# Down product of a feed-forward layer: seven block products in place of eight, with block sums made by GpSimd

### What does this kernel compute?

```python
    mix = jnp.concatenate([y_a, y_b, y_c, y_d], axis=-1) @ w_out
    x = x + gt1 * mix

    h2 = _rmsnorm(x, g_ffn) * (1 + sc2) + sh2
    g = h2 @ f_w_gate
    u = h2 @ f_w_up
    gconv, new_fconv = _causal_dwconv(g, f_conv, f_conv_w, f_conv_b)
    x = x + gt2 * ((jax.nn.silu(gconv) * u) @ f_w_down)
...
y_prompt = _rmsnorm(xp, g_final)
y_sample = _rmsnorm(xs, g_final)
```

### What does the change do?

The down product of a span is made as one level of the Winograd form of Strassen's product. The span's tiles are taken in pairs (3, 3 and 2 pairs), the 22 hidden blocks as 11 pairs, and the 1024 columns as two halves, so that seven products of 11 steps replace eight; the single tile of the sample streams is multiplied plainly beside them in the last span. Products are collected in six PSUM banks (seven and eight in the last span), and ScalarE and VectorE copy and add them out into three buffers. The sums of the weight blocks are made by GpSimd in the mixers, a sixteenth for each of 16 tiles, and kept in HBM; those of the activations by GpSimd in the gate and up stage. Gating and residual of most tiles move from VectorE to GpSimd. Down steps are written out without loops, with three operand slots and five raw slots.

The core of the diff (the new down step and the new GpSimd work; bookkeeping of buffers and semaphores is cut):

```diff
+D1, D2, D6, D5, D7, D3, D4, DX = range(1, 9)
+STRAIGHT = (D1, D6, D7, D4)
+MID_OF = {D1: "a11", D2: "a12", D6: "s2", D5: "s1", D7: "s3", D3: "s4", D4: "a22"}
+NRING, NRAWS = 3, 5
...
+        pairs = [3, 3, 2]
+        def products_of(s):
+            if s < LAST:
+                return [(which, k) for which in (D1, D2, D6, D5, D7, D3, D4) for k in range(QF)]
+            return ([(which, k) for which in (D1, D2, D6, D5) for k in range(QF)] +
+                    [(which, k) for k in range(QF) for which in (D7, DX)] +
+                    [(which, k) for which in (D3, D4) for k in range(QF)])
...
+            def terms(n, outs, last_step, parts):
+                slot = n % NRING
+                for lhs, rhs, s_ready in parts:
+                    if s_ready:
+                        pe.wait_ge(s_ready[0], s_ready[1])
+                    for i, b, begins in outs:
+                        last = t.matmul(flat_bank(b), lhs[slot][:, i * P:(i + 1) * P], rhs[slot], skip_group_check=True,
+                                        start=begins and lhs is a_hi and rhs is b_hi, stop=last_step and lhs is a_lo)
                 return last
...
+            def weights_high(s, n):
...
+                    act.wait_ge(s_used, base[s] + n - NRING + 1)
+                act.wait_ge(s_braw[n % NRAWS], weights_landed(s, n))
+                a_.activation(b_hi[n % NRING], b_raw[n % NRAWS], ACT.Copy).then_inc(s_dhi, 1)
...
+            def mid_sums(s, q):
...
+                pool.wait_ge(s_mid, s * KF + 2 * q + 2)
+                if n:
+                    pool.wait_ge(s_mst_sums, 16 * n)
...
+                g.tensor_tensor(s1, a21, a22, ALU.add).then_inc(s_msum, 1)
+                pool.wait_ge(s_msum, 4 * n + 1)
+                g.tensor_tensor(s2, s1, a11, ALU.subtract).then_inc(s_msum, 1)
+                g.tensor_tensor(a21, a11, a21, ALU.subtract).then_inc(s_msum, 1)
+                pool.wait_ge(s_msum, 4 * n + 3)
+                g.tensor_tensor(s4, a12, s2, ALU.subtract).then_inc(s_msum, 1)
```

```diff
 def mixers(...):
+            def load_down_weights(i):
+                if i:
+                    sp.wait_ge(E["down_sums_stored"], 16 * 4 * sum(len(sum_pieces(n)) for n in range(i)))
...
+            def store_down_sums(i):
+                sp.wait_ge(E["down_sums_made"], 4 * (i + 1))
...
+            def sum_down_weights(i):
+                b11, b12, b21, b22 = (w[:] for w in ws)
+                pool.wait_ge(E["down_raw_loaded"], 16 * 4 * sum(PIECES_OF_SET[:i + 1]))
+                g.tensor_tensor(b11, b12, b11, ALU.subtract).then_inc(E["down_sums_made"], 1)
+                g.tensor_tensor(b12, b22, b12, ALU.subtract).then_inc(E["down_sums_made"], 1)
+                pool.wait_ge(E["down_sums_made"], 4 * i + 2)
+                g.tensor_tensor(b22, b22, b11, ALU.subtract).then_inc(E["down_sums_made"], 1)
+                pool.wait_ge(E["down_sums_made"], 4 * i + 3)
+                g.tensor_tensor(b21, b21, b22, ALU.subtract).then_inc(E["down_sums_made"], 1)
...
                 if i + 1 < NT:
                     prepare_rows(i + 1)
+                sum_down_weights(i)
                 pool.wait_ge(E["yb_var"], i + 1)
                 g.tensor_tensor(rsb[:], var[:], c["minus_half"][:], ALU.pow).then_inc(E["rstd_b"], 1)
```

More of the change, by code:

```diff
@@ L2979, in feed_forward_tiles @@
     tile("tap", [P, 4])
-    for name in ("mean", "rstd"):
-        tile(name, [P, 2])
-    tile("ss", [P, 4])
+    sb("f_small", [P, 24])
     with ExitStack() as overlaid:
@@ L2989, in feed_forward_tiles @@
     tile("mid_raw", [P, HALF], n=2)
+    tile("far", [P, 3, 512])
+    tile("ss", [P, 2 * (NT + 1)])
+    tile("mean", [P, NT + 1])
+    tile("rstd", [P, NT + 1])
     return F
@@ new lines, in feed_forward, with end_of, alone_part, mids_at @@
+        down = [products_of(s) for s in range(NSP)]
+        base = [sum(len(down[r]) for r in range(s)) for s in range(NSP + 1)]
+        def end_of(s, which):
+            return down[s].index((which, QF - 1))
+        def alone_part(s, which):
+            return {D1: (0, "le"), D2: (0, "lo"), D3: (1, "lo"), DX: (1, "le")}.get(which) if s == LAST else None
+        def mids_at(s):
+            w, h = spans[s][2], pairs[s] * P
+            return {"a11": 0, "s3": h, "le": 2 * h, "a12": w, "a22": w + h, "lo": w + 2 * h, "s1": 2 * w, "s2": 2 * w + h,
+                    "s4": 2 * w + 2 * h}
@@ new lines, in mid_pieces, with mid_width, mids_landed @@
+        def mid_pieces(s, which):
+            at, h, other = mids_at(s), pairs[s] * P, alone_part(s, which)
+            if which == DX:
+                return [(at["le"], 0, P)]
+            return [(at[MID_OF[which]], 0, h)] + ([(at[other[1]], h, P)] if other else [])
+        def mid_width(s, which):
+            return sum(w for _, _, w in mid_pieces(s, which))
+        def mids_landed(s, n):
+            return 16 * sum(len(mid_pieces(r, down[r][m][0])) for r in range(s + 1) for m in range(len(down[r]))
+                            if m % NRAWS == n % NRAWS and (r < s or m <= n))
@@ new lines, in weights_landed, with product_done, pair_count @@
+        def weights_landed(s, n):
+            return 16 * sum(1 for r in range(s + 1) for m in range(len(down[r])) if m % NRAWS == n % NRAWS and (r < s or m <= n))
+        def product_done(s, which):
+            return s_used, base[s] + end_of(s, which) + 1
+        def pair_count(s, i):
+            return sum(pairs[:s]) + i + 1
+        halves, tiles = [], []
+        for s_ in range(NSP):
+            m_, t_ = pairs[s_], first_tile[s_]
+            lone = s_ == LAST
+            halves.append([(t_ + i, 0, left, i) for i in range(m_)] + [(t_ + 2 * m_, 0, left, m_)] * lone +
+                          [(t_ + m_ + i, 1, far, i) for i in range(m_)] +
+                          [(t_ + i, 1, right, i) for i in range(m_)] + [(t_ + 2 * m_, 1, right, m_)] * lone +
+                          [(t_ + m_ + i, 0, left, i) for i in range(m_)])
+            tiles.append([(t_ + i, right, i) for i in range(m_)] + [(t_ + 2 * m_, right, m_)] * lone +
+                         [(t_ + m_ + i, far, i) for i in range(m_)])
@@ new lines, in feed_forward, with stored_before, gate_of @@
+        half_at = {h[0:2]: n for n, h in enumerate(sum(halves, []))}
+        tile_at = {h[0]: n for n, h in enumerate(sum(tiles, []))}
+        half_base = [sum(len(halves[r]) for r in range(s)) for s in range(NSP)]
+        def stored_before(s, i, late):
+            return 32 * sum(1 for r in range(NSP) for t, buf, n in tiles[r] if n == i and (
+                r < s or (r == s and late and buf is right)))
+        def gate_of(t, half):
+            return ffn_gate[:, 1 if t == NT else 0, half * 512:(half + 1) * 512]
@@ L3283, in load_mid @@
[L3283 to L3296, removed]
@@ new lines, in load_weights @@
+            def load_weights(s, n):
+                which, k = down[s][n]
+                if n >= NRAWS:
+                    sp.wait_ge(s_dlo, base[s] + n - NRAWS + 1)
+                of = WEIGHT_OF[which]
+                if of[0] is None:
+                    src = wd[2 * k + of[1]][:, of[2]:of[2] + 512]
+                else:
+                    if s == 0 and k == 0:
+                        sums_stored(sp)
+                    src = S["wd_sums"][of[0], k]
+                sp.dma_start(b_raw[n % NRAWS], src).then_inc(s_braw[n % NRAWS], 16)
@@ new lines, in load_mids @@
+            def load_mids(s, n):
+                which, k = down[s][n]
+                if n >= NRAWS:
+                    sp.wait_ge(s_mlo, base[s] + n - NRAWS + 1)
+                if k == QF - 1 and which in (D1, D2, D6):
+                    for stored in {D1: (s_mst[0],), D2: (s_mst[1],), D6: (s_mst_sums,)}[which]:
+                        sp.wait_ge(stored, 16 * QF * (s + 1))
+                elif k == 0 and which in (D1, D2, D6):
+                    stored = {D1: s_mst[0], D2: s_mst[1], D6: s_mst_sums}[which]
+                    sp.wait_ge(stored, 16 * (QF * s + QF - 1))
+                for at, to, w in mid_pieces(s, which):
+                    sp.dma_start(a_raw[n % NRAWS][:, to:to + w], S["mid_ops"][s, k][:, at:at + w]
+                                 ).then_inc(s_araw[n % NRAWS], 16)
@@ L3343, in unit @@
                 static = isinstance(f, int)
-                if static and f >= KF - 2:
-                    load_dn(s, 0, 0, f - (KF - 2))
+                if static and f == KF - 2:
+                    sp.wait_ge(s_lo[4], f + (s * KF + 1))
+                    for n in range(2):
+                        load_weights(s, n)
+                        load_mids(s, n)
+                elif static and f == KF - 1:
+                    sp.wait_ge(s_lo[4], f + (s * KF + 1))
+                    for n in range(2, NRAWS):
+                        load_weights(s, n)
+                    load_mids(s, 2)
                 elif early_unit(s, q, j):
@@ L3363, in unit, with load_early @@
                     load_up(s, 1, 0)
-                store_mid(s, q, j)
```

(250 more changed lines are left out.)

714 lines of the change are left out of this document (238 added, 476 removed).

### What did one profiled run look like?

The page is one execution under the profiler, slowest core; times in us unless marked ns, Lnnn a source line. Parts: engine busy times, 40 slices in busy tenths (PEclk is TensorE's granted clock), DMA queues, the critical chain, the costliest instruction groups (busy, mean ns, idle before and its releaser), DMA issues.

```text
span 2826.3 us, 42948 instructions
## 1 busy us (share of the span) xinstructions
PE 2687.7 (95%) x15479; PEld 2380.1 (84%) x15479; DVE 1490.0 (53%) x2851; ACT 1129.1 (40%) x1949; POOL 258.6 (9%) x412
## 2 busy tenths in 40 slices
PE   4999999999887999999799999999999999999998
PEld 2888888999755777777799997789999888999987
DVE  3433334324237666665777776645444664645546
ACT  1333324333332545444544444433333443434444
POOL 0100000000023434342000000000000000000000
PEclk7999999999878999999899999999999999999999
DMA  9443425222455444343777775758777575887756
GB/s 322 140 148 112 149 97 163 91 69 72 126 212 184 138 143 137 124 145 110 236 249 245 239 239 194 260 161 266 218 231 219 201 258 180 274 267 259 247 186 211
DMA packets 355271, 531.44 MB, mean 188 GB/s; under 512 B 28084, under 2 KB 253510, under 8 KB 354930
## 3 DMA queue, kind: packets, MB, share of 16 engines
q1 hardware_dynamic: 348836, 522.61, 56.0%
q10 hardware_dynamic: 6288, 6.88, 0.8%
HBM read 390.88 MB, written 140.75 MB: 188 GB/s over the span
## 4 chain that ended last, share of the span: by engine, by line
PE 44%; DMA 4%; DVE 2%; issue 1%; ACT 1%; SPq 1%; DVEq 0%; POOL 0%; POOLq 0%; ACTq 0%
PE acc_ps L3523 13%; PE acc_ps L3510 10%; PE acc_ps L3511 10%; PE acc_ps L3512 10%; DMA f_raw_g<-in_f_w_down 2%; DMA f_w_lo<-scratch_sums 1%; PE acc_ps L3574 1%; DMA f_sum<-in_f_w_down 0%; DVE f_y L4053 0%; DMA scratch_sums<-f_w_lo 0%; ACT f_w_hi L3733 0%; DVE f_xr L4047 0%; DVE f_h_lo L4027 0%; DVE f_w_lo L3984 0%; DVE f_h_lo L4022 0%
## 5 line engine op out<-in xcount | busy, mean ns | idle before, releaser
L3510 PE MATMUL acc_ps<-f_h_hi,f_w_hi 128*128 128x384 f32 (+1 forms) x1816 | 601.4, 331 | 16.2 <-PEq L4278 6.0
L3512 PE MATMUL acc_ps<-f_h_hi,f_w_lo 128*128 128x384 f32 (+1 forms) x1816 | 596.2, 328 | 0.0
L3511 PE MATMUL acc_ps<-f_h_lo,f_w_hi 128*128 128x384 f32 (+1 forms) x1816 | 595.5, 328 | 0.0
L3510 PEld LDWEIGHTS acc_ps<-f_h_hi,f_w_hi 128*128 128x128 f32 x1816 | 343.5, 189 | 19.0 <-issue 12.0
L3511 PEld LDWEIGHTS acc_ps<-f_h_lo,f_w_hi 128*128 128x128 f32 x1816 | 342.9, 189 | 0.1
L3512 PEld LDWEIGHTS acc_ps<-f_h_hi,f_w_lo 128*128 128x128 f32 x1816 | 342.6, 189 | 0.0
L965 PE MATMUL p_unit<-w_in_hi,p_ht_hi 128*128 128x512 f32 (+1 forms) x544 | 205.9, 379 | 9.8 <-DVE p_ht_lo L704 7.5
L3984 DVE TENSOR_TENSOR f_w_lo<-f_raw_g,f_w_hi 128x1024 fp32r<-128x1024 f32 x104 | 127.3, 1224 | 163.2 <-PE acc_ps L3523 106.4
L965 PE MATMUL p_unit<-w_in_hi,p_ht_lo 128*128 128x512 f32 (+1 forms) x544 | 201.3, 370 | 0.0
L965 PE MATMUL p_unit<-w_in_lo,p_ht_hi 128*128 128x512 f32 (+1 forms) x544 | 201.0, 370 | 0.0
L1078 PE MATMUL p_unit<-p_ht_hi,w_in_hi 128*128 128x384 f32 (+1 forms) x576 | 190.3, 330 | 2.1 <-ACT p_m L512 1.2
(11 more groups left out here) (596 smaller groups left out, 4964.6 us busy)
## 6 DMA issues: line engine op xcount, KB each, us to landing
f_raw_g<-in_f_w_down SPq DMA_DIRECT2D x114, 512.0 KB, 3.5
f_w_hi<-scratch_sums SPq DMA_DIRECT2D x84, 512.0 KB, 4.4
f_w_lo<-scratch_sums SPq DMA_DIRECT2D x84, 512.0 KB, 5.5
f_raw_g<-in_f_w_gate SPq DMA_DIRECT2D x64, 512.0 KB, 4.3
scratch_sums<-f_w_hi SPq DMA_DIRECT2D x44, 512.0 KB, 2.7
scratch_sums<-f_w_lo SPq DMA_DIRECT2D x44, 512.0 KB, 3.5
f_mid_raw<-scratch_mid SPq DMA_DIRECT2D x110, 192.0 KB, 3.3
scratch_mid<-f_mids SPq DMA_DIRECT2D x44, 384.0 KB, 2.7
```

The costliest lines, as they stand in the source:

```text
L3510: t.matmul(dst, hi, h_hi[:, op, k, 0:w], start=(opening and k == 0), stop=False, skip_group_check=True)
L3511: t.matmul(dst, hi, h_lo[:, op, k, 0:w], start=False, stop=False, skip_group_check=True)
L3512: last = t.matmul(dst, lo, h_hi[:, op, k, 0:w], start=False, stop=(k == 3), skip_group_check=True)
```

### What were the times without the change?

| what | value |
|---|---|
| time, median of 3 runs | 2823.0 us (2821.31 to 2824.18) |
| span of the profiled execution | 2826.3 us |
| PE (TensorE matmuls) busy | 2687.7 us, 95% |
| DVE (VectorE) busy | 1490.0 us, 53% |
| ACT (ScalarE) busy | 1129.1 us, 40% |
| POOL (GpSimd) busy | 258.6 us, 9% |
| HBM read, written | 390.88 MB, 140.75 MB |

### Faster or slower?

Change in run time: +3.2%.

The change made the kernel slower: 2914.8 us (median of 4 runs, 2914.0 to 2918.5) against 2823.6 us before (median of 4 runs, 2821.3 to 2827.5), a ratio of 1.0317 with a 95% interval of 1.0302 to 1.0332. The forecast was 2728 us.

A forecast was written before the change was run, and what follows sets the result against it. TensorE was taken to set the time where the change acts, with added work mostly hidden: 2823 - 103 (matmuls saved) + 8 (mixers, stage starts, tail) = 2728 us, range 2712 to 2762.

The forecast's parts named there:

- The stores wait for them, with much slack.: Gate and up stage: stores wait for GpSimd's four added 384-wide sums per pair of units, with ample slack.
- 264 go, at 389 ns: 103 us.: Down product: matmuls fall from 2244 to 1980, saving 103 us, all on TensorE's path.
- A step of nine matmuls lasts 3.5 us, and the split ... should fit beside it.: Down product: splitting a step's 896 columns and the copies out of PSUM should hide beside 3.5 us of matmuls.
- I allow 8 us for mixers slipping, stage starts and a similar tail.: Whole kernel: 8 us added to the forecast for slipping mixers, stage starts and a similar tail.
- the row I named: Mixers: GpSimd's 959 ns for 256 columns, from which four 352-wide differences were estimated at 4 to 5 us a tile.
- The way to slower that I named: Mixers: 4.5 us differences plus 3 us load waits in all 16 tiles add 120 us, giving 2840 us; slower 0.03.

### Why was the prediction wrong?

The main cause: the down product needs fewer matmuls, as forecast, but GpSimd's sums of the activations were put in front of the loads of the next block, because SyncE issues stores and loads in one order. That cost 99 us in the gate and up products of spans 2 and 3. With nothing changed but that order in the queue the kernel took 2810.5 us in place of 2914.8, and those two stages 324.4 and 274.9 us, as before the change. Of the 187 us between the forecast and the measured time these 99 are one part. Another 85 are the saving in the down products, which came to 18 us in place of 103.

- *"The stores wait for them, with much slack."* This step failed. The stores themselves had slack: issued later, behind the loads, they cost the two stages nothing. What had none was the queue that issues them. A block's weight sums (4 loads of 512 KB) are loaded into the buffers that the block before has just freed, so their issue must follow that moment closely. In the changed kernel SyncE stands at the store until GpSimd's four sums of some 5 us are made, then issues three stores and two weight loads, and the weight sums come after. TensorE's waits for these loads went from 3.7 us to 70 us. Of the 99 us lost in the two stages about 65 are idle time of TensorE (70.2 us against 5.6). The other 35 are time in which it was busy longer (629.8 against 594.4 us) over the same matmuls: the mean granted clock of the two stages fell from 1.00 and 0.99 to 0.96 and 0.90, with parts of them at 0.50 behind idle stretches (it was 0.50 from 2450 to 2460 us, around the end of the longest wait, 9.6 us; 9 matmuls fell into the 2 us from 2458 us on, and 16 into the 2 us from 2460 us on, at 0.99). With the sums cut to 32 columns, with the same stores and the same order, the kernel took 2840.2 us: the length of the wait at the head of the queue sets the loss. The trace shows the wait at the issue: SyncE's stores were issued at 1978.66 us, right behind the last sum, and the loads from 1980.38 us on.

- *"264 go, at 389 ns: 103 us."* The count of the matmuls saved was right, the price was not. This step failed too. 389 ns is how long one matmul is on its way, not how far apart two are. The timeline of PE in the down product, of before and after (start, us, group of matmuls):

```profile
1791.67 1.52 PE L3523 MATMUL acc_ps<-f_w_hi 128*128 128x512 f32 x6
1793.03 1.52 PE L3523 MATMUL acc_ps<-f_w_hi,f_w_lo 128*128 128x512 f32 x6
1794.39 1.52 PE L3523 MATMUL acc_ps<-f_w_lo,f_w_hi 128*128 128x512 f32 x6
```

```profile
1792.25 0.84 PE L3621 MATMUL acc_ps<-f_w_hi 128*128 128x512 f32 x3
1792.93 0.84 PE L3621 MATMUL acc_ps<-f_w_lo,f_w_hi 128*128 128x512 f32 x3
1793.61 0.84 PE L3621 MATMUL acc_ps<-f_w_hi,f_w_lo 128*128 128x512 f32 x3
```

  Six start every 1.36 us and three every 0.68: 227 ns each. So 264 matmuls are worth 264 x 0.227 = 60 us. The page before could have told: 660 matmuls of 391 ns are 258 us, and the group's busy time stands there as 172.1. The matmuls overlap, with 389 ns for one and 227 ns from start to start.

- *"A step of nine matmuls lasts 3.5 us, and the split ... should fit beside it."* At 227 ns a step is 2.04 us, so the loads and splits had much less room. Of the 60 us the changed kernel's down products got 18, in part because each started with a wait: the raw operands from the fourth step on were issued behind the last store, and so behind GpSimd's sums too (8.0 us the longest wait). With the stores in both stages moved behind the loads, the last one behind those of the first steps, the three down products took 487 us in place of 525, a gain of 38, and the kernel 2793.1 us. What keeps the other 22 us was not tried. In that run VectorE is busy for 24.97 of 25 us in the stretch from 1750 us on, where 97 matmuls start and in the next 25 us 112, which makes it the first to look at.

- *"I allow 8 us for mixers slipping, stage starts and a similar tail."* The mixers were judged well: they start the feed-forward part 5.3 us later, and GpSimd's four differences took about 3.8 us a tile, inside its idle time. I had estimated 4 to 5; the row I named, 959 ns for 256 columns, gives 5.3 for four of 352. The stage starts were underrated: the down products' waits of 29.6 us alone, against 8.4 before.

- *The way to slower that I named*, GpSimd in front of the power in the mixers at 2840 us, was the right engine in the wrong stage. In the mixers SyncE has to wait for GpSimd's differences as well before it stores them, but it came to that store late: in one tile the last difference ended at 992.2 us and the stores were issued from 1001.18 us on, and the list of SyncE's waits has none for GpSimd in this stage. The new loads and stores only took time of the queue, and it had that to spare: its wait for VectorE at the store of a finished tile, next in the queue, was 113.6 us over the stage before and 58.7 us after.

### What carries over to other kernels?

When a store comes to wait for a new producer, look at what stands behind it in the same issuing queue, not only at who needs the stored bytes: a load there that must follow closely when its buffer is freed inherits the wait, and moving the store behind the load can give it back without touching the work (104 us here). Price a matmul by the distance between starts in the timeline (or, in a stretch of such matmuls alone, by PE's busy time over the count of all: 182.21 us for 798, 228 ns each, in span 1's down product before), never by the duration of one. A saving that shortens the bottleneck's step also shrinks the room in which everything else was hidden: work the steps out again at the new length.

### What did the runs show of the hardware?

- The waits cost more than their length, and the granted clock was lower with them: in span 3's gate and up stage the waits for loads rose from 3.5 to 44.1 us, and the stage by 61 us, with a granted clock of 0.90 in place of 0.99. PE was idle there for 44.3 us in place of 5.4 and busy for 293.8 in place of 270.6 with the same matmuls.
- Instructions of VectorE and of GpSimd took longer where the two overlapped in a stretch of span 1's down product. The low part of 512 columns of down weights (L4087) took VectorE 675 ns at best, 693 in the median and 1789 ns at most in span 1's down product. The timelines of VectorE and of GpSimd around the longest one, in the changed kernel:

```profile
1755.04 1.75 DVE L4155 TENSOR_TENSOR f_h_lo<-f_part,f_h_hi 128x1536 fp32r<-128x1536 f32 x1
1756.70 1.79 DVE L4087 TENSOR_TENSOR f_w_lo<-f_raw_g,f_w_hi 128x512 fp32r<-128x512 f32 x1
1758.41 1.65 DVE L4092 TENSOR_TENSOR f_w_lo<-f_mid_raw,f_w_hi 128x384 fp32r<-128x384 f32 x1
...
1762.76 0.68 DVE L4124 TENSOR_TENSOR f_left<-acc_ps,f_left 128x512 f32<-128x512 f32 x1
```

```profile
1755.20 2.74 POOL L3912 TENSOR_TENSOR f_left<-f_left,f_gate 128x512 f32<-128x512 f32 x1 [50.79 <-DVE f_left L4124]
1758.02 1.62 POOL L3920 TENSOR_TENSOR f_left<-f_left,f_xh 128x512 f32<-128x512 f32 x1
...
1762.50 1.48 POOL L3920 TENSOR_TENSOR f_left<-f_left,f_xh 128x512 f32<-128x512 f32 x1
```

  GpSimd's gating took 2.74 us beside VectorE's long subtraction and the split behind it, against 1.68 and 1.73 us for the next two, beside splits alone (at 1760.74 and 1763.94 us). VectorE's two splits took 1.79 and 1.65 us beside GpSimd's gating and adding, against 0.68 and 0.55 us at 1751.52 and 1752.12 us, where GpSimd was idle. VectorE's sum with one operand in PSUM (L4124, at 1762.76 us) took 0.68 us beside GpSimd's adding, and 0.69 us at 1754.44 us, where GpSimd was idle.
